# Attention scores and value mixing in three float32r passes each, with their low parts made on VectorE

**Profiler page.** One profiled execution on the slowest core, in us unless ns is written; L12 is line 12 of the kernel. 1 busy time (PEld: TensorE's weight loads), 2 busy tenths in 40 slices (PEclk: granted clock), 3 DMA queues, 4 the chain that ended last, 5 costly groups with the idle time before them and its releaser, 6 DMA issues.

```text
span 948.2 us, 12500 instructions
## 1 busy us (share of the span) xinstructions
PE 928.1 (98%) x5068; PEld 800.5 (84%) x5068; DVE 724.2 (76%) x971; ACT 576.6 (61%) x730; POOL 1.4 (0%) x9
## 2 busy tenths in 40 slices
PE   4999999999999999999999999999999999999996
PEld 3898888988888888888889889888888888888885
DVE  5887898787867867767867688888878676866755
ACT  4578889764356644555345889887435564545540
POOL 0000000000000000000000000000000000000000
PEclk9999999999999999999999999999999999999998
DMA  9546444584485655566453544456756656555621
GB/s 330 159 160 200 135 156 156 185 303 166 156 266 183 200 195 178 194 201 207 157 162 122 204 159 157 132 179 192 261 177 216 229 185 203 189 179 196 202 90 45
DMA packets 118457, 174.62 MB, mean 184 GB/s; under 512 B 3968, under 2 KB 78976, under 8 KB 117888
## 3 DMA queue, kind: packets, MB, share of 16 engines
q1 hardware_dynamic: 118256, 173.79, 55.1%
q10 hardware_dynamic: 144, 0.03, 0.0%
HBM read 172.76 MB, written 1.05 MB: 183 GB/s over the span
## 4 chain that ended last, share of the span: by engine, by line
PE 97%; DVE 1%; DMA 1%; ACT 0%; SPq 0%; issue 0%; DVEq 0%
PE ring L541 16%; PE ring L543 16%; PE ring L542 16%; PE ring L594 9%; PE ring L590 9%; PE ring L593 5%; PE ring L591 5%; PE misc L543 5%; PE misc L541 5%; PE misc L542 4%; PE misc L771 2%; PE misc L809 1%; PE misc L829 1%; PE ring L714 1%; DMA sb_hb<-in_w_in_dram 1%; PE ring L725 1%
## 5 line engine op out<-in xcount | busy, mean ns | idle before, releaser
L1245 DVE TENSOR_TENSOR sb_w_lo<-sb_raw,sb_w_hi 128x2048 fp32r<-128x2048 f32 x138 | 294.7, 2148 | 67.5 <-ACT sb_w_hi L925 67.4
L925 ACT CAST sb_w_hi<-sb_raw 128x2048 fp32r<-128x2048 f32 x138 | 246.2, 1795 | 16.1 <-DMA sb_raw<-in_w_proj_rnn_dram 3.9
L541 PE MATMUL ring<-sb_w_hi,sb_x_both 128*128 128x512 f32 x272 | 108.1, 397 | 0.0
L594 PE MATMUL ring<-sb_x_both,sb_w_hi 128*128 128x512 f32 x272 | 107.6, 396 | 0.0
L590 PE MATMUL ring<-sb_x_both,sb_w_hi 128*128 128x512 f32 x272 | 107.5, 395 | 0.0
L543 PE MATMUL ring<-sb_w_hi,sb_x_both 128*128 128x512 f32 x272 | 106.1, 390 | 0.0
L542 PE MATMUL ring<-sb_w_lo,sb_x_both 128*128 128x512 f32 x272 | 106.0, 390 | 0.0
L593 PE MATMUL ring<-sb_x_both,sb_w_lo 128*128 128x256 f32 x272 | 75.7, 278 | 0.0
L591 PE MATMUL ring<-sb_x_both,sb_w_lo 128*128 128x256 f32 x272 | 75.4, 277 | 0.0
L541 PE MATMUL ring<-sb_x_both,sb_w_hi 128*128 128x256 f32 x256 | 73.0, 285 | 0.0
L543 PE MATMUL ring<-sb_x_both,sb_w_lo 128*128 128x256 f32 x256 | 72.4, 283 | 0.0
(11 more groups left out here) (223 smaller groups left out, 2085.8 us busy)
## 6 DMA issues: line engine op xcount, KB each, us to landing
sb_raw<-in_w_in_dram SPq DMA_DIRECT2D x40, 1024.0 KB, 5.2
sb_raw<-in_w_up_dram SPq DMA_DIRECT2D x34, 1024.0 KB, 5.2
sb_raw<-in_w_down_dram SPq DMA_DIRECT2D x18, 1024.0 KB, 4.9
sb_raw<-in_w_proj_attn_dram SPq DMA_DIRECT2D x8, 1024.0 KB, 5.0
sb_raw<-in_w_proj_rnn_dram SPq DMA_DIRECT2D x8, 1024.0 KB, 5.1
sb_hb<-in_w_up_dram SPq DMA_DIRECT2D x8, 1024.0 KB, 5.2
sb_raw<-in_w_out_dram SPq DMA_DIRECT2D x6, 1024.0 KB, 6.0
sb_raw<-in_w_ple_gate_dram SPq DMA_DIRECT2D x6, 1024.0 KB, 5.7
```

The source lines that it names most:

```text
L541: nc.tensor.matmul(dst, lhs[0], rhs[0], start=first, stop=False)
L594: last = nc.tensor.matmul(bank_of(*key), hi[:, cols], x_both[:, k + 1], start=False, stop=k + 2 == KT)
L925: nc.scalar.copy(hi_at[home][:, at], raw_at[home][:, at]).then_inc(s_hi_part, 1)
L1245: nc.vector.tensor_tensor(lo_at[home][:, 0:size], raw_at[home][:, 0:size], hi_at[home][:, 0:size].bitcast(F32), ALU.subtract).then_inc(s_s ...
```

**Starting point.**

| | us |
|---|---|
| timed runs: median, lowest, highest | 950.35, 950.13, 951.21 |
| span of the profiled execution, first to last instruction | 948.2 |
| PE busy (share of the span) | 928.1 (98%) |
| DVE busy, ACT busy | 724.2 (76%), 576.6 (61%) |
| busy in 115 to 135 us (20 us): PE, DVE, ACT | 20.00, 19.28, 19.93 |
| busy in 85 to 155 us (70 us): PE, DVE, ACT | 70.00, 60.88, 63.04 |
| layer 2, round 3: `attn_out` of round 2 on DVE starts; `turn_probs` on PE starts | 625.10; 627.38 |

**Task.**

```python
z = h @ w_in[i]
q, k, v, xr, yr, ga, gr = jnp.split(z, split_points, axis=-1)
...
logits = jnp.einsum('bnqhgd,bnkhd->bnhgqk', qb, kb,
                    preferred_element_type=jnp.float32) * (HEAD_DIM ** -0.5)
logits = jnp.where(valid[None, :, None, None], logits, -1e30)
probs = jax.nn.softmax(jnp.concatenate([logits, sink_col], axis=-1), axis=-1)[..., :-1]
out = jnp.einsum('bnhgqk,bnkhd->bnqhgd', probs.astype(v.dtype), vb)
```

**Patch.** Scores and mixing take three float32r passes each. The copies that turned queries, keys and probabilities already went through on ScalarE now write float32r high parts; ScalarE also copies `v` to a high part. VectorE makes the low parts: five subtractions of 128x512 for queries and keys (`qk_lo`), one for the values (`v_low`) and one of 128x1024 per round for the probabilities (`probs_low`). ScalarE's `probs_back` now stands ahead of the next cast of weights and VectorE's `probs_low` ahead of the next subtraction of weights, and the last of the turns of queries stands behind the scores of round 0. The hunks that only declare semaphores are left out.

```diff
@@ -282,9 +282,12 @@
 
         h = sb("h", [P, TT, D])
         lnp = sb("lnp", [P, 2, D])
-        qk = sb("qk", [P, TT, QK_HEADS, HEAD_DIM])
-        v = sb("v", [P, TT, KV_HEADS, HEAD_DIM])
-        qkT = sb("qkT", [P, QK_HEADS, SEQ])
+        qk, at = sb_at("qk", [P, TT, QK_HEADS, HEAD_DIM])
+        v_hi = again("v_hi", [P, TT, KV_HEADS, HEAD_DIM], F32R, at + 4 * KT * SEQ)
+        v, at = sb_at("v", [P, TT, KV_HEADS, HEAD_DIM])
+        v_lo = again("v_lo", [P, TT, KV_HEADS, HEAD_DIM], F32R, at)
+        qkT, at = sb_at("qkT", [P, QK_HEADS, SEQ], F32R)
+        p_lo = again("p_lo", [P, TT, GROUP, P], F32R, at)
         yg = qk[:, :, :, :].rearrange("p t h d -> p (t h d)")[:, 0:KT * SEQ].rearrange(
             "p (k s) -> p k s", k=KT)
         hf = lnp[:, :, :].rearrange("p i (k s) -> p (i k) s", s=SEQ)
@@ -294,7 +297,8 @@
         ga = sb("ga", [P, TT, D])
         gr = xT[:, :, :].rearrange("p (t a) s -> p t (a s)", t=TT)
         soft = sb("soft", [P, GROUP, SEQ])
-        pT = sb("pT", [P, TT, GROUP, P])
+        pT, at = sb_at("pT", [P, TT, GROUP, P])
+        p_hi = again("p_hi", [P, TT, GROUP, P], F32R, at)
         scan_in, at = sb_at("scan_in", [P, 2, 4, SEQ])
         decay_a, root_m = scan_in[:, 0], scan_in[:, 1]
         scan_hi = again("scan_hi", [P, 2 * 4 * SEQ], F32R, at)
@@ -427,6 +435,12 @@
         def half_of(name):
             return second["gv".index(name[0])]
 
+        def qk_lo_of(pair):
+            first = 2 * pair
+            if first < HEADS:
+                return a_lo[:, first:first + 2, :]
+            return a_hi[:, 0:HEADS, :].rearrange("p (g i) s -> p g i s", g=KV_HEADS)[:, :, 0, :]
+
         def wide_half(j, name, hh):
 
             return 4 * j + 2 * "gv".index(name[0]) + hh + 1
@@ -789,7 +803,7 @@
                     if i == 0:
                         pe.wait_ge(s_rope_step, value("rope_step", l, 6))
                     if i == 4:
-                        pe.wait_ge(s_qk_ready, value("qk_ready", l, 4))
+                        pe.wait_ge(s_qk_lo_ready, value("qk_lo_ready", l, 4))
                     for j in range(2):
                         for t in range(TT):
                             last = turn(misc[:, min(i, 3), (2 * j + t) * P:(2 * j + t + 1) * P],
@@ -800,15 +814,16 @@
 
                 g, b = divmod(r, TT)
                 if r == 0:
-                    pe.wait_ge(s_qk_ready, value("qk_ready", l, 4))
+                    pe.wait_ge(s_qk_lo_ready, value("qk_lo_ready", l, 3))
                 else:
                     if r == TT:
-                        pe.wait_ge(s_qk_ready, value("qk_ready", l, 5))
+                        pe.wait_ge(s_qk_lo_ready, value("qk_lo_ready", l, 5))
                     pe.wait_ge(s_exp_done, value("exp_done", l, 5 * r))
+                keys = [qkT[:, HEADS + g, :], a_hi[:, GROUP * g, :]]
                 for i in range(GROUP):
-                    last = nc.tensor.matmul(misc[:, i // 2, SEQ * (i % 2):SEQ * (i % 2 + 1)],
-                                            qkT[:, GROUP * g + i, b * P:(b + 1) * P], qkT[:, HEADS + g, :],
-                                            start=True, stop=True)
+                    head = GROUP * g + i
+                    last = three(misc[:, i // 2, SEQ * (i % 2):SEQ * (i % 2 + 1)],
+                                 [x[:, head, b * P:(b + 1) * P] for x in (qkT, a_lo)], keys, True, True)
                 last.then_inc(s_scores, 1)
 
             def turn_probs(l, r):
@@ -824,10 +839,11 @@
 
             def mix_values(l, r):
 
-                pe.wait_ge(s_probs_back, value("probs_back", l, r + 1))
+                pe.wait_ge(s_v_ready, value("v_ready", l, 1))
+                pe.wait_ge(s_probs_lo, value("probs_lo", l, r + 1))
                 for kb in range(TT):
-                    last = nc.tensor.matmul(misc[:, 2, :], v[:, kb, r // TT, :], pT[:, kb, :, :],
-                                            start=kb == 0, stop=kb == TT - 1)
+                    last = three(misc[:, 2, :], [x[:, kb, r // TT, :] for x in (v_hi, v_lo)],
+                                 [p_hi[:, kb, :, :], p_lo[:, kb, :, :]], kb == 0, kb == TT - 1)
                 last.then_inc(s_mixed, 1)
 
 
@@ -851,12 +867,12 @@
                     if name == "ga0":
                         turn_qk(l, range(4))
                     half(l, name, 1)
-                    if name == "ga0":
-                        turn_qk(l, [4])
                     if 3 <= i <= 6:
                         turn_probs(l, i - 3)
                     if 2 <= i <= 5:
                         scores(l, i - 2)
+                    if name == "ga0":
+                        turn_qk(l, [4])
                 pe.wait_ge(s_attn_ready, value("attn_ready", l, ROUNDS))
                 token_unit(l, "pa0", attn)
                 token_unit(l, "pa1", attn)
@@ -1027,7 +1043,7 @@
 
             def probs_back(l, r):
                 act.wait_ge(s_probs_turned, value("probs_turned", l, r + 1))
-                nc.scalar.copy(pT[:, :, :, :].rearrange("p a g t -> p (a g t)"),
+                nc.scalar.copy(p_hi[:, :, :, :].rearrange("p a g t -> p (a g t)"),
                                misc[:, 2:4, :].rearrange("p a n -> p (a n)")).then_inc(s_probs_back, 1)
 
             def attn_out(l, r):
@@ -1158,6 +1174,8 @@
                     if name == "ga0":
                         qk_copies(l, range(4))
                     gate_curves(l, i)
+                    if 3 <= i <= 6:
+                        probs_back(l, i - 3)
                     split_to(l, name, 1)
                     if name == "kv":
                         unit_out(l, name)
@@ -1165,8 +1183,9 @@
                         conv_base(l, i + 2)
                     if name == "ga0":
                         qk_copies(l, [4])
-                    if 3 <= i <= 6:
-                        probs_back(l, i - 3)
+                        all_emptied(act, l, [("kv", t) for t in range(TT)])
+                        nc.scalar.copy(v_hi[:, :, :, :].rearrange("p t h d -> p (t h d)"),
+                                       v[:, :, :, :].rearrange("p t h d -> p (t h d)")).then_inc(s_v_hi, 1)
                     if i % 2 == 1:
                         root(l, i // 2)
                     if name == "gr0":
@@ -1418,6 +1437,15 @@
                 nc.vector.tensor_tensor(x1, rope_t[0][:, 0], rope_t[0][:, 1], ALU.subtract).then_inc(s_rope_step, 1)
                 nc.vector.tensor_tensor(x2, rope_t[1][:, 0], rope_t[1][:, 1], ALU.add).then_inc(s_rope_step, 1)
 
+            def qk_lo(l, steps):
+
+                for i in steps:
+                    dve.wait_ge(s_qk_ready, value("qk_ready", l, i + 1))
+                    pair = QK_PAIRS[i]
+                    nc.vector.tensor_tensor(qk_lo_of(pair), misc[:, min(i, 3), :].rearrange("p (h s) -> p h s", h=2),
+                                            qkT[:, 2 * pair:2 * pair + 2, :].bitcast(F32),
+                                            ALU.subtract).then_inc(s_qk_lo_ready, 1)
+
             def softmax_max(l, r):
 
                 g, b = divmod(r, TT)
@@ -1446,6 +1474,23 @@
                 for i in range(GROUP):
                     last = nc.vector.tensor_scalar(soft[:, i, :], soft[:, i, :], sm[:, 5, i:i + 1], None, ALU.mult)
                 last.then_inc(s_probs, 1)
+
+            def v_low(l):
+                dve.wait_ge(s_v_hi, value("v_hi", l, 1))
+                nc.vector.tensor_tensor(v_lo[:, :, :, :].rearrange("p t h d -> p (t h d)"),
+                                        v[:, :, :, :].rearrange("p t h d -> p (t h d)"),
+                                        v_hi[:, :, :, :].rearrange("p t h d -> p (t h d)").bitcast(F32),
+                                        ALU.subtract).then_inc(s_v_ready, 1)
+
+            def probs_low(l, r):
+
+                dve.wait_ge(s_probs_back, value("probs_back", l, r + 1))
+                if r == 0:
+                    dve.wait_ge(s_scores, value("scores", l, TT))
+                nc.vector.tensor_tensor(p_lo[:, :, :, :].rearrange("p a g t -> p (a g t)"),
+                                        misc[:, 2:4, :].rearrange("p a n -> p (a n)"),
+                                        p_hi[:, :, :, :].rearrange("p a g t -> p (a g t)").bitcast(F32),
+                                        ALU.subtract).then_inc(s_probs_lo, 1)
 
             def attn_out(l, r):
                 g, b = divmod(r, TT)
@@ -1623,13 +1668,21 @@
                         softmax_norm(l, i - 3)
                     if i >= 4:
                         attn_out(l, i - 4)
+                    if name == "ga0":
+                        qk_lo(l, range(4))
                     if i + 1 < 2 * RNN_BLOCKS:
                         conv_lo(l, i + 1)
                     split_to(l, f"rg{i // RNN_BLOCKS}", i % RNN_BLOCKS)
                     gate_input(l, i)
+                    if i == 3:
+                        v_low(l)
+                    if 3 <= i <= 6:
+                        probs_low(l, i - 3)
                     split_to(l, name, 1)
```

(8 more changed lines are left out.)

**Outcome.** The kernel needs nearly the same time, 0.17% more.

The kernel with the change takes 952.02 us (median of 14 runs, 951.35 to 952.90) against 950.09 us before (14 runs, 949.96 to 951.21): a ratio of 1.0017, with a 95% interval of 1.0011 to 1.0024. It is slower by 1.9 us. The span of the profiled execution is 949.9 us, after 948.2.

What follows compares the result with a forecast made beforehand. TensorE was taken to bound the attention stage, VectorE and ScalarE following closely. Per layer, 3.7 us of new waiting against 2.8 us saved loses about 1 us, 2 us in all: 952.0 us, range 946.5 to 955.

Steps and rivals of the forecast that it cites:

- the sum itself: Attention, per layer: 3.7 us of TensorE waiting against 2.8 us saved, about 1 us lost, 2 us in all.
- the saving: Scores and mixing on TensorE: three passes save 0.35 us twice a round, 5.6 us in all at most.
- the waiting: TensorE before the turns of rounds 1 and 3: waits of 1.7 and some 2 us, 3.7 us per layer.
- The lag of VectorE ahead of the turn of round 1: VectorE arrives about 1.5 us later: 0.6 for the fifth query subtraction, 0.9 for the delayed cast.
- The wait there: Before round 1's turn: slack 0.8 us, VectorE 1.5 us later, TensorE 1.0 us earlier, so TensorE waits 1.7 us.
- about 2 us were expected: Round 3: from a slack of 1.6 us and VectorE's grown lag, TensorE waits some 2 us more.
- VectorE's lag there: In round 3: VectorE's lag has grown to about 3 us by another delayed cast.
- The way to the other side that the prediction named: VectorE's and ScalarE's idle time swallows delayed casts; 0.8 us waiting left per layer, 946.4 us; faster by over 0.2%: chance 0.28.
- The lag before round 3: VectorE's lag grows from about 1.5 us at round 1 to about 3 us at round 3.
- 0.8 us of slack: Before round 1's turn: attn_out ends at 127.7, the turn starts at 128.50, so VectorE is 0.8 us early.

**Why the prediction was right.**

The forecast was 952.0 us, slower by about 2 us than the 950.35 us known then, and 952.02 us was measured, against 950.09 us before. Its reason held too: TensorE's matmuls get shorter, and it then waits longer than it saved, because the attention's softmax and the casts of weights reach it later through VectorE and ScalarE. That the two times agree to 0.02 us is luck: the sum itself, twice 0.9 us on top of 950.35, gives 952.15, and the saving and the waiting were each put too high by 0.4 to 0.5 us per layer. The measured ratio, 1.0017, lies within 0.2%, which was given a chance of 0.30; slower by more than that had been given 0.42.

In what follows, a round is one of the four parts of a layer's attention (0 to 3); its turn is TensorE's transposing of its probabilities, as the turn of the queries is that of queries and keys; a unit is one of the eight blocks of matrix products between which the attention is laid (0 to 7); the gates of a unit are the recurrent gates that TensorE computes between the unit's two halves.

**The main cause.** The three-pass products save TensorE 2.4 us per layer, 4.9 us in all, and TensorE loses 3.2 us per layer, 6.4 us in all, in waits that were not there before. Two pieces of added work make it wait: ScalarE's copy of the turned probabilities ahead of a cast of weights, and one of VectorE's subtractions, the fifth of the queries. With the three passes alone, no low parts made, and the copy left behind the cast, the kernel took 946.09 us. With only the copy moved ahead of the cast it took 950.42 us. With the ten subtractions per layer on top of that, which is the change, it took 952.02 us, and 950.57 us when only the fifth subtraction of queries was left out of it.

**What does the delaying.** Two pieces of work on two chains.
- From the turn of the queries to the turn of round 1's probabilities the chain runs through VectorE's softmax of round 0, ScalarE's exponentials, the gate curves, the copy of probabilities, the cast of weights, and VectorE's work behind it. The fifth subtraction of queries (0.60 us) stands on it, and with that one left out the turn of round 1 came 0.56 us earlier after that of the queries.
- The copy of probabilities (1.00 us) stands ahead of the cast, and in units 3 and 5 VectorE waits for that cast. With no low parts at all, having the copy ahead of the cast instead of behind it cost 4.3 us (950.42 against 946.09 us). From the turn of round 2 on TensorE over this copy, the cast and VectorE back to the turn of round 3 it takes 18.87 us, whether or not low parts are made, where TensorE's own work needs 17.48.

**What costs next to nothing.** The subtractions for values and probabilities, 5.2 us per layer and the greater part of VectorE's new work, stand inside the wait for the cast in units 3 and 5 and on neither chain in the others: without them the kernel took 951.58 us, which its interval does not tell from the change, and the turn of round 1 came 42.81 us after that of the queries, as with them. So VectorE's busy time, 76% before and 78% after, says nothing of the price.

**The terms of the sum.** The saving was put at 5.6 us at most, from passes 0.23 us apart and the float32 rounds; it is 4.9. The lag of VectorE ahead of the turn of round 1 was put at 1.5 us, 0.6 for the fifth subtraction and 0.9 for the delayed cast; it is 1.51, counted from the turn of the queries, and its two parts show one by one: with the copy moved and no low parts made it is 0.90, and leaving the fifth subtraction out of the change brings it from 1.51 down to 0.95. The wait there was put at 1.7 us; 0.85 was found, because TensorE had already lost 0.96 us before the gates of unit 4, which the sum did not have. There it waits for ScalarE to empty a PSUM bank (the tanh of unit `ga1`). Of the 0.96 us, 0.62 is ScalarE's lateness, which comes from the fifth subtraction through the softmax of round 0 and not from the copy: with the copy moved and no low parts made the tanh came 31.91 us after the turn of the queries, against 31.90 before, 32.52 in the change and 31.94 in the change without the fifth. The other 0.34 is lost without any lateness, since TensorE itself comes earlier; it is lost with the three passes alone too. In round 3, about 2 us were expected and 1.09 found, with 0.30 more before the gates of unit 6. VectorE's lag there was put at about 3 us; it is 2.46, and the prediction's own terms, 1.5 and a second delayed cast of 0.9, come to 2.4. Together 3.7 us per layer were forecast and 3.2 found, against 2.8 forecast and 2.4 found as saved. The errors of both sides nearly cancel. The way to the other side that the prediction named, idle time that swallows the delay, was half true: it swallowed the subtractions for values and probabilities, but not the delayed casts.

**Where the reason was too simple.** The lag before round 3 was taken as one that grows from round to round. The stretch from the turn of round 2 to that of round 3 starts at TensorE itself: with the low parts made and float32 products left in place, TensorE reached the turn of round 2 0.66 us later after the turn of round 1, and the wait for round 3 was still there; the kernel took 953.86 us. And the place of the copy has no fixed price. Without low parts it costs 4.3 us. With the copy and the low part of the probabilities both moved back behind the cast, and all low parts made, the kernel took 952.10 us, the same as the change, since then mixing waits for the low part (1.77 us in round 0).

The copy's effect rests on ScalarE working through its order strictly. In the trace ScalarE idles 0.57 us for TensorE's turn of round 1 and begins the cast behind it at 131.74 us, where the kernel before, with the cast first, began it at 129.22. The Trainium skill, page "PSUM — Partial Sum Buffer", section "Engine vs sequencer instructions", says that ScalarE's and VectorE's queues are strict FIFO; for ScalarE the trace agrees.

**What to carry to other kernels.**

When an engine is busy all through a stage, find for each meeting point how early the other side arrives: here 0.8 us of slack stood against 1.5 us of delay. Price added work by whether it stands in a wait or on the chain to the next meeting point, not by its length: 0.6 us on the chain cost more than 5.2 us in a wait. Moving a copy forward on one engine delays everything between its new place and its old one, so ask who waits for what it now precedes.

**What the runs showed of the hardware.**

A float32 product of 128x256 holds TensorE for 0.43 us (1.73 us for four) and one of 128x512 for 0.86 us (1.72 for two), 3.6 and 3.7 times the 0.12 and 0.23 us of a float32r pass of the same shape, and it stands as two records in the trace. Three float32r passes are therefore shorter, but only by a fifth: 1.39 against 1.72 us for a round of mixing.

The Trainium skill, page "FP8 and Floating Point Precision", section "TensorE Precision Notes", says that true FP32 takes four passes through the array; the measured cost is a little under four float32r passes.

The profile prints TensorE's idle time against ends that are modelled, and so shows too little of it: a wait with 0.69 us in brackets lost 0.85 us by the starts of the matmuls on both sides of it, and with the three passes alone 0.34 us per layer was lost at the gates of unit 4 with no idle time printed at all.
